# Paired expert weight loads with 16 KB rows, stacked output parts, and a reordered last chunk of the output projection

## The diff under test

Loads from unit 2 on (`JOINED`) are paired: gate with gate, up with up, down with down. A pair goes into two slots that lie side by side as one transfer with rows of 16 KB, issued when both slots are free; where the earliest two free slots are two of the three single ones, it is issued as two loads. The down weights are laid out by partition with `(p c)` in place of `(c p)`, and the turned activations follow. High and low parts of a unit's result are stacked over 128 partitions, so that `sums` has one matmul with 128 rows where it had two with 64. The first load of `x` has 6 of 16 blocks of 128 columns, the second 10. The last output chunk goes tile by tile with the second tile in two halves, and the router's steps are reordered: a square root on ScalarE in place of a power on GpSimd, comparisons by blocks, low parts later.

```diff
+JOINED = 2 * PAIRS
+TOGETHER, SINGLE = ((0, 1), (2, 3), (4, 5), (10, 11), (7, 8), (12, 13)), (6, 9, SLOTS)
+X_FIRST = 6
...
-        wd_rows = exp_w_down[0].rearrange("e (c p) d -> e c p d", p=P)
+        wd_rows = exp_w_down[0].rearrange("e (p c) d -> e p (c d)", c=FC)
...
+        for k in range(JOINED // PAIRS, A + 1):
+            hidden_pairs = [(PAIRS * k + j, PAIRS * k + j + 2) for j in (0, 1, 4, 5)]
+            for n, m in hidden_pairs + ([] if k == A else [(PAIRS * k + j, PAIRS * k + j + 1) for j in (8, 10)]):
+                apart_slots = tuple(sorted(SINGLE, key=lambda s: users[s][-1])[:2])
+                s, r = min(TOGETHER + (apart_slots,), key=lambda sr: max(users[sr[0]][-1], users[sr[1]][-1]))
+                whole = (s, r) in TOGETHER
+                take(n, s, s)
+                take(m, r, s if whole else r)
...
+            def load_joined(n, m, whole):
+
+                eng.wait_ge(S.pair_used, max(before[n], before[m]) + 1)
+                if not whole:
+                    for q in (n, m):
+                        load_pair(LOADS[q][1], LOADS[q][2], slot_of[q], slot_in[slot_of[q]])
+                    return
+                _, e, j = LOADS[n]
+                if j < HID_PAIRS:
+                    src = (wg_rows, wu_rows)[j % 2][ds(e, 1), :, j // 2 * 2 * PW:(j // 2 + 2) * 2 * PW]
+                else:
+                    src = wd_rows[ds(e, 1), :, (j - HID_PAIRS) * D:(j - HID_PAIRS + 2) * D]
+                eng.dma_start(w_both[slot_of[n]][:, :, :, :].rearrange("p s a n -> p (s a n)"), src.rearrange("e p n -> (e p) n")).then_inc(slot_in[slot_of[n]], 16)
...
-            eng.wait_ge(hn_lo_ready, NT * BLOCKS)
+            eng.wait_ge(hn_lo_ready, NT * BLOCKS + 1)
...
             def y_high(U, k):
 
                 eng.wait_ge(U.pair_used, PAIRS * (k + 1) if U is X else used(k, PAIRS))
-                eng.activation(y_hi[:, :, :], ps[:, 3:5, :], ACT.Copy).then_inc(U.y_hi_ready, 1)
+                for i in range(2):
+                    for side in range(2):
+                        eng.activation(y_parts[0:C, i, side, :], ps[side * C:(side + 1) * C, 3 + i, :], ACT.Copy)\
+                           .then_inc(U.y_hi_ready, 1)
...
+            def sums(t, i, bank):
+
+                for side in range(2):
+                    ins = eng.matmul(ps[:, bank + side, :], back[:, t * P:(t + 1) * P], y_parts[:, i, side, :],
+                                     start=True, stop=True)
+                return ins
```

More of the change, by code:

```diff
@@ L392, in first @@
             return isinstance(h, int) and h < 2
-        slot_of, before, landed = [], [], []
+        slot_of, before, landed, signal = [], [], [], []
         queue, users = collections.deque(range(SLOTS)), {}
@@ L403, in build, with take @@
             landed.append(16 * len(users[s]))
+            signal.append(s)
+        joined = []
+        def take(n, s, signalled):
+            before[n] = users[s][-1]
+            users[s].append(n)
+            slot_of[n], signal[n] = s, signalled
+        for n in range(JOINED, len(LOADS)):
+            users[slot_of[n]].remove(n)
+        arrivals = {s: len(ns) for s, ns in users.items()}
+        for k in range(JOINED // PAIRS, A + 1):
[6 more added lines that the diff above has]
+                take(m, r, s if whole else r)
+                for q, at in ((n, s),) if whole else ((n, s), (m, r)):
+                    arrivals[at] += 1
+                for q in (n, m):
+                    landed[q] = 16 * arrivals[signal[q]]
+                joined.append((n, m, whole))
+        for n in range(PAIRS * A + HID_PAIRS, len(LOADS)):
+            s = min(range(SLOTS + 1), key=lambda s: users[s][-1])
+            take(n, s, s)
+            arrivals[s] += 1
+            landed[n] = 16 * arrivals[s]
         def h_part(t, i):
@@ L552, in _ @@
                 load_static(n)
-            for n in range(17, X_AT):
+            for n in range(17, JOINED):
                 load_static(n)
+            for n, m, whole in joined:
+                if n < X_AT:
+                    load_joined(n, m, whole)
             eng.wait_ge(tab_ready, 1)
@@ L720, in _ @@
             eng.wait_ge(cols_ready, 1)
-            for c in range(KC // 2):
+            for c in range(TURNED):
                 xt_high(c)
             hi_half(0)
-            for c in range(KC // 2, TURNED):
-                xt_high(c)
             hi_half(1)
@@ L865, in _, with square, root, high @@
                     hi(OUT0 + m, m % OUT_RING, chunk_use(m % OUT_RING, "out", m // OUT_RING))
-                if q % 4 == 3:
+                if q % 4 == 3 and q + 1 < N_OUT:
                     block_out(q // 4)
+            eng.activation(stat[:, 93:94], stat[:, NH:NH + 1], ACT.Sqrt, scale=-1.0).then_inc(sqrt_set, 1)
+            last, end = BLOCKS - 1, BLOCK // 2
+            def square(t, c0, c1, at):
+                eng.wait_ge(sqrt_set, 1)
+                eng.activation(sq_junk[:, 0:c1 - c0], h_res[:, t, c0:c1], ACT.Square, accum_out=stat[:, at:at + 1]).then_inc(h_sq, 1)
+            def root(t):
+                eng.wait_ge(half_sq, t + 1)
+                eng.activation(stat[:, HRT + t:HRT + t + 1], stat[:, HSQ + BLOCKS * t + last:HSQ + BLOCKS * t + last + 1], ACT.Sqrt,
+                               bias=stat[:, HRS + t:HRS + t + 1], scale=1.0 / D).then_inc(h_root, 1)
+            def high(t, c0, c1):
+                eng.activation(hn_hi[:, t, :, c0 // KC:c1 // KC], h_res[:, t, c0:c1].rearrange("p (q c) -> p c q", c=KC), ACT.Copy)\
+                   .then_inc(hn_hi_ready, 1)
+            eng.wait_ge(h_ready, NT * last + 1)
+            square(0, last * BLOCK, D, HSQ + last)
+            eng.wait_ge(h_sq, NT * last + 1)
+            high(0, last * BLOCK, D)
+            root(0)
+            eng.wait_ge(h_half, 1)
+            square(1, last * BLOCK, D - end, HSB)
+            eng.wait_ge(h_sq, NT * last + 2)
+            high(1, last * BLOCK, D - end)
+            eng.wait_ge(h_half, 2)
+            square(1, D - end, D, HSQ + BLOCKS + last)
+            eng.wait_ge(h_sq, NT * last + 3)
+            root(1)
+            high(1, D - end, D)
             def x_out(n):
@@ L906, in _ @@
                     eng.wait_ge(rt_max, 2)
-                    eng.activation(rt[:, 15, :, 6:11], rt[:, 15, :, 1:6], ACT.Exp).then_inc(rt_exp, 1)
+                    for t in range(NT):
+                        eng.activation(rt[:, 15, t, 6:11], rt[:, 15, t, 1:6], ACT.Exp, scale=stat[:, HRS + t:HRS + t + 1])\
+                           .then_inc(rt_exp, 1)
             for k in range(B):
@@ L1247, in _ @@
                 m = q + OUT_RING
[L1248 to L1252, removed]
+                if q % 4 == 3 and q + 1 < N_OUT:
+                    for t in range(NT):
+                        residual(q // 4, t)
+                if q == N_OUT - 5:
+                    lo(OUT0 + m - 1, (m - 1) % OUT_RING)
+                if m < N_OUT and q != N_OUT - 6:
                     lo(OUT0 + m, m % OUT_RING)
@@ L1258, in _ @@
                         rest(q // 4, t)
-            last = BLOCKS - 1
+            last, end = BLOCKS - 1, BLOCK // 2
             for t in range(NT):
@@ L1263, in _ @@
                 step.done(eng.tensor_reduce(stat[:, HRS + t:HRS + t + 1], sums, AX.X, ALU.add))
[L1264 to L1276, removed]
+                ins = eng.tensor_scalar(stat[:, HRS + t:HRS + t + 1], stat[:, HRS + t:HRS + t + 1], 1.0 / D, EPS, ALU.mult, ALU.add)
+                ins.then_inc(half_sq if t == 0 else dve_step, 1)
+            step.k += 1
+            step.wait()
+            w = rt[:, :, :, :].rearrange("p a b c -> p (a b c)")
+            rows = NT * (NG + 1)
+            more, beaten, v = w[:, 0:16 * rows], w[:, 160:160 + 4 * rows], w[:, 256:256 + 4 * rows]
@@ L1277, in _, with half_residual, half_scaled @@
+            step.mark(eng.memset(more, 0.0))
+            residual(last, 0)
+            def half_residual(i):
+                c0 = last * BLOCK + i * end
+                h = h_res[:, 1, c0:c0 + end]
+                eng.tensor_tensor(h, ps[:, LAST_HALF[i], i * end:(i + 1) * end], h, ALU.add).then_inc(h_half, 1)
+            def half_scaled(i):
                 eng.wait_ge(half_turned, i + 1)
-                eng.tensor_tensor(h_t[:, 1, i * BLOCK // 2:(i + 1) * BLOCK // 2].rearrange("p (i n) -> p i n", i=2),
-                                  ps[:, TURN_HALF[i], i * BLOCK // 2:(i + 1) * BLOCK // 2].rearrange("p (i n) -> p i n", i=2),
+                eng.tensor_tensor(h_t[:, 1, i * end:(i + 1) * end].rearrange("p (i n) -> p i n", i=2),
+                                  ps[:, TURN_HALF[i], i * end:(i + 1) * end].rearrange("p (i n) -> p i n", i=2),
@@ L1286, in _ @@
[L1286 to L1294, removed]
@@ L1295, in _, with half_rest @@
-            step.wait()
[L1296 to L1303, removed]
+            def half_rest(i):
+                c0 = last * BLOCK + i * end
+                qs = slice(c0 // KC, (c0 + end) // KC)
```

(123 more changed lines are left out.)

98 lines of the change are left out of this document (47 added, 51 removed).

## The computation

```python
h = h + jnp.concatenate([lru_out, att_out], axis=-1) @ w_out[l]          # 2048 x 2048
xt = rmsnorm(h, norm2_g[l])
# router: top 1 of 4 groups, then top 2 of its 4 experts -> gate[n, 16]
y = jnp.zeros_like(xt)
for e in range(N_EXPERTS):                                               # 16 experts
    he = jax.nn.silu(xt @ w_gate[e]) * (xt @ w_up[e])                    # 2048 x 512, twice
    y = y + gate[:, e:e + 1] * (he @ w_down[e])                          # 512 x 2048
h = h + y
out = rmsnorm(h, final_norm_g)[:, N_META:]
```

## Where the time went without the edit

| what | value |
|---|---|
| time, median of three | 870.28 us |
| profiled execution, time and span | 869.48 us, 867.7 us |
| TensorE busy | 832.4 us (96%) |
| VectorE, ScalarE busy | 420.1 us, 272.2 us |
| DMA, whole span | 266.42 MB, mean 307 GB/s |
| chain that ended last | PE 81%, DMA 12%, DVE 4% |
| expert loads of 1 MB, issue to landing (median) | gate 17.8 us, up 17.4 us, down 18.9 us |

### Profiler output for the unedited kernel

How to read it: one execution, slowest core, us unless ns; L and a number is a source line. 1 busy time by engine, 2 the same in 40 slices (tenths; PEclk the granted TensorE clock), 3 DMA queues, 4 the chain that set the end, 5 groups by cost and what they waited for, 6 DMA issues and landing times.

```text
span 867.7 us, 12287 instructions
## 1 busy us (share of the span) xinstructions
PE 832.4 (96%) x4920; PEld 546.2 (63%) x4920; DVE 420.1 (48%) x650; ACT 272.2 (31%) x429; POOL 48.3 (6%) x78
## 2 busy tenths in 40 slices
PE   7999999999999999999999999999999999898984
PEld 7999999999999988887443444434443444233331
DVE  5876666677888854656174222322233222312207
ACT  6544444436777643442111111111110111001113
POOL 2200000001332300000000000000000000000000
PEclk9999999999999999999999999999999999999998
DMA  9755555566565488669999999999999999999993
GB/s 251 167 149 144 144 144 144 146 181 177 167 191 154 143 305 333 234 247 389 400 378 401 421 421 420 421 421 422 420 421 421 421 422 421 421 422 420 421 416 139
DMA packets 128064, 266.42 MB, mean 307 GB/s; under 512 B 9635, under 2 KB 93700, under 8 KB 103940
## 3 DMA queue, kind: packets, MB, share of 16 engines
q1 hardware_dynamic: 127810, 265.63, 81.7%
q10 hardware_dynamic: 210, 0.18, 0.1%
HBM read 263.69 MB, written 2.10 MB: 306 GB/s over the span
## 4 chain that ended last, share of the span: by engine, by line
PE 81%; DMA 12%; DVE 4%; ACT 1%; issue 1%; SPq 1%; DVEq 0%; ACTq 0%
PE ps L1900 21%; PE ps L1917 10%; PE ps L1588 9%; PE ps L1583 9%; PE ps L1584 8%; PE ps L1779 7%; DMA w_slot<-in_exp_w_up 6%; PE ps L1927 4%; PE ps L1786 3%; DMA w_slot<-in_exp_w_down 3%; PE ps L1873 2%; DMA raw<-in_w_in 2%; PE ps L1672 1%; PE ps L1650 1%; DVE h_res L1387 1%
## 5 line engine op out<-in xcount | busy, mean ns | idle before, releaser
L1900 PE MATMUL ps<-w_slot,x_t 128*64 128x512 f32 x960 | 239.4, 600 | 5.7 <-DMA w_slot<-in_exp_w_up 5.7
L1583 PE MATMUL ps<-xt_hi,w_hi 128*128 128x272 f32 (+1 forms) x640 | 163.2, 290 | 1.3 <-DVE xt_lo L969 0.7
L1584 PE MATMUL ps<-xt_lo,w_hi 128*128 128x272 f32 (+1 forms) x640 | 159.6, 285 | 0.0
L1900 PEld LDWEIGHTS ps<-w_slot,x_t 128*64 128x64 f32 x960 | 75.5, 136 | 126.0 <-issue 125.3
L960 DVE TENSOR_TENSOR w_lo<-raw,w_hi 128x2048 fp32r<-128x2048 f32 x55 | 125.5, 2285 | 34.1 <-ACT w_hi L698 33.7
L1374 DVE SCALAR_TENSOR_TENSOR h_res<-ps,gates,h_res 128x1024 f32<-128x1024 f32 x60 | 76.8, 1283 | 127.0 <-PE ps L1927 127.0
L698 ACT ACTIVATE w_hi<-raw 128x2048 fp32r<-128x2048 f32 x55 | 105.3, 1915 | 96.0 <-DMA raw<-in_w_in 55.9
L1583 PEld LDWEIGHTS ps<-xt_hi,w_hi 128*128 128x128 f32 x640 | 120.4, 188 | 4.9 <-issue 2.5
L1584 PEld LDWEIGHTS ps<-xt_lo,w_hi 128*128 128x128 f32 x640 | 120.5, 188 | 0.3
L1917 PE MATMUL ps<-w_slot,h_f 128*64 128x512 f32 x424 | 97.7, 605 | 8.1 <-DVE h_f L1406 7.8
L897 ACT ACTIVATE gu_sb<-ps,tok 128x512 f32<-128x512 f32 x16 | 11.0, 688 | 237.2 <-PE ps L1900 237.2
(11 more groups left out here) (281 smaller groups left out, 847.2 us busy)
## 6 DMA issues: line engine op xcount, KB each, us to landing
w_slot<-in_exp_w_gate SPq DMA_DIRECT2D x62, 1024.0 KB, 17.8
w_slot<-in_exp_w_up SPq DMA_DIRECT2D x58, 1024.0 KB, 17.4
w_slot<-in_exp_w_down SPq DMA_DIRECT2D x53, 1024.0 KB, 18.9
raw<-in_w_in SPq DMA_DIRECT2D x39, 1024.0 KB, 5.7
raw<-in_w_out SPq DMA_DIRECT2D x16, 1024.0 KB, 5.0
w_late<-in_exp_w_up SPq DMA_DIRECT2D x6, 1024.0 KB, 17.5
w_late<-in_exp_w_down SPq DMA_DIRECT2D x4, 1024.0 KB, 22.7
w_slot<-in_exp_w_down SPq DMA_DIRECT2D x8, 512.0 KB, 21.2
```

The source lines that it names most:

```text
L1583: eng.matmul(o, w_hi[s][:, k, :], act_hi[:, k, t0:], start=(k == 0), stop=False, skip_group_check=True)
L1584: eng.matmul(o, w_hi[s][:, k, :], act_lo[:, k, t0:], start=False, stop=False, skip_group_check=True)
L1900: ins = eng.matmul(ps[side * C:(side + 1) * C, bank, :], x(2 * j + c), w_slot[slots[side]][:, half, c * F:(c + 1) * F], start=(j + c == 0) ...
```

## On the chip

The edit hardly moved the run time (+0.36%).

The changed kernel takes 873.41 us (median of 11 runs), 870.38 us in the 11 runs of the kernel before beside it: a ratio of 1.0036, with 95% between 1.0026 and 1.0047. It is slower by 0.36%, 3.0 us between the medians. The profiled execution took 874.73 us, its span is 873.0 us.

The account below looks back on a forecast made before the run. The prediction took the stream of expert weights to set the end. Its terms, 6 us less, 3.5 us more and 1.5 us less, gave about 4 us less: 866.0 us, between 859.5 and 871.5 us.

Parts of the forecast that it names:

- What counts is the time of the stream and how often it runs dry.: Where the change acts, the stream of expert weights sets the end; TensorE waits from 700 us, DMA busy at 421 GB/s.
- The sum for the stream: Over the stage's weight stream: 6 us less, 3.5 us more, 1.5 us less, about 4 us less in all.
- Long rows, 6 us less: Expert weight loads: 16 KB rows save 1.6 to 2.1%; 130 of 152 paired loads gain 5.2 to 6.8 us.
- A dry start, 3.5 us more: Start of the stage: paired loads wait for later slots, so the stream runs dry for 3 to 4 us more.
- Router and last chunk, 1.5 us less: Start of the stage: reordered router and last output chunk free slots 1 to 2 us earlier, returning part of the loss.
- The first loads of x: Split of the first load of x into 6 and 10 blocks: counted as nothing.
- Stacked parts shorten TensorE.: Stacked high and low parts of a unit's result shorten TensorE, which has slack later; no size given.
- The slow side, 874 us: Strongest way to be slower: long rows bring no rate, pairs starve the queue by 5 us; slower had chance 0.16.

## Looking back

### Why the prediction was wrong

The prediction said 866.0 us, between 859.5 and 871.5 us, and faster with a chance of 0.62. The kernel takes 873.4 us, 0.36% more than before.

**The main cause** is how TensorE waits, not how much it is sent. Paired, the gate and up weights of two quarters of a unit's hidden product are four 1 MB loads that have to land before the first matmul of the two, where it was two. With every load single, and only TensorE's waits made as coarse as with pairs (four loads for the hidden product, two for the down product), the kernel took 872.9 us against 869.5, 0.41% (0.30 to 0.52) more. That is as much as the whole loss of the change, 0.36% (0.26 to 0.47). With no pairs at all and the rest of the change kept, the loss was gone: 869.9 us against 870.0 (ratio 0.9987, between 0.9968 and 1.0007). In the trace of the changed kernel TensorE had its last wait for weights end at 781.6 us and was then busy or held by its own chain to the end, while the input ended at 848.3 us, only 0.3 us later than before. Before, it waited for weights still at 840.8 us.

**"What counts is the time of the stream and how often it runs dry."** This is the step that failed. It counted only when the last weights arrive, and put nothing down for TensorE having to wait for a larger piece. It took the stream for the bound because the chain ended in a load. But TensorE was almost as long: from 736 us on, where its waits began, they were 0.3 to 1.3 us each, 6.0 us in total. An engine with so little slack becomes the bound when its data come in coarser pieces, even if the last byte is on time. A cue was there: from 500 to 700 us the unit took 27.2 us of TensorE, and 12 loads of 1.05 MB at 421 GB/s take 29.9 us, so TensorE, once late, could make up at most 2.7 us a unit.

**The sum for the stream** was off too. It said 6 us less for long rows, 3.5 us more for a dry start, 1.5 us less for the router and the last chunk: 4 us less. By the ends of the input, from one trace of each kernel, it was 3.1 less, 4.4 more and 1.0 less, together 0.3 us more. So of the 7.4 us between forecast and result some 4.3 us are sizes of these three terms, and the other 3 us, without which the time would have been within the range, are TensorE's. The next three paragraphs take the terms one by one.

**Long rows, 6 us less.** The mechanism was right: a higher rate. The stream ran at 427 GB/s from 560 to 620 us where it had 421, 1.4% with about five in six of the paired loads in long rows (126 of 152, 130 were forecast), near the 1.6 to 2.1% that were forecast for all in long rows. (One of the three rates behind that forecast was read too simply: in the stretch with 370 GB/s 386 of the 3354 packets, a third of the bytes, had rows of 8 KB and not of 2 KB. With these taken out I estimate some 92 ns for a row of 2 KB, and a fixed 8 to 18 ns a row in place of 10 to 13.) The gain was 3.1 us at the end of the input, about half, because the rate was at 426 to 428 GB/s from 560 to 780 us only, 220 us: the start was limited by slots, from 500 to 560 us it was 420 GB/s, and the last loads are single. The fixed cost of a row fits the Trainium skill's "DMA: Bandwidth & Descriptors" (section "Why small descriptors are slow (HBM only)"), which names a fixed overhead per packet in the engine's inner bus on trn2; the four rates here agree in kind, rate divided by busy share is 279, 370, 417 and 423 GB/s with rows of 512 B, mostly 2 KB, 8 KB and mostly 16 KB (the last is 427 / 1.01).

**A dry start, 3.5 us more.** Right in cause and near in size: with the pairs issued as pairs but as two loads with rows of 8 KB, the input ended 4.4 us later than with no pairs (851.4 and 847.0 us). It ate the gain of the long rows. With pairs from unit 4 on instead of unit 2, the dry stretch moved to 480 to 500 us and cost 6.0 us of stream (295 GB/s in place of 421), and the kernel took 875.4 us.

**Router and last chunk, 1.5 us less.** TensorE began the first unit at 399.1 us in place of 400.4 us, 1.2 us earlier, and with no pairs the input ended 1.0 us earlier (847.0 and 848.0 us). The first loads of x, taken as nothing, were not nothing: the first matmul of the projection came 1.9 us later (16.0 and 14.1 us), and the output projection 0.6 us later (293.8 and 293.2 us). None of the gain can be seen in the time: with no pairs the ratio was 0.9987 (0.9968 to 1.0007). Part was given back at the tail, where the last wait for a load ended at 840.7 and 840.9 us in the kernels with no pairs and before, but VectorE's step at the end of the chain began at 862.7 and 862.1 us. The result of a unit is now copied in four pieces of 64 partitions, at the tail 2.45 and 2.85 us on ScalarE and VectorE in place of 1.02 and 1.23 us. I did not test these parts one by one.

**"Stacked parts shorten TensorE."** They didn't. A combining step takes as long from its start to the next matmul either way, 0.66 us before (773.10 to 773.76 us) and 0.65 us after (776.12 to 776.77 us): before, two matmuls with 64 rows each began together and took the time of one.

**The slow side, 874 us**, was near in time, by luck: it had pairs starve the queue by 5 us, which was near (4.4 us), but also had long rows bring no rate, and they did.

How the coarse wait turns into 3 us is shown only in part. Stretches of the changed kernel around its last wait, with the clock in the eighth column of numbers (before the DMA share):

```profile
782.00:787.00 5.00, 5.00 (x17) 1.63 (x13) 0.00 (x0) 0.00 (x0) 0.00 (x0) 0.66 1.00 424
787.00:795.00 8.00, 5.79 (x24) 2.06 (x24) 3.67 (x5) 1.07 (x2) 0.00 (x0) 1.00 0.99 420
795.00:804.00 9.00, 8.97 (x34) 3.35 (x36) 0.00 (x0) 0.10 (x1) 0.00 (x0) 0.81 1.03 433
```

After waiting 2.23 us, until 781.6 us, TensorE ran partly at its lower level, 1.2 of 2.4 GHz (0.66 in the mean of 5 us), and 16 matmuls took 5.36 us where they take 3.67. After the turn of the hidden product the down product took 8.83 us where it takes 7.14. That is 1.7 us each. The kernel before had the second fall too (8.65 us at 788.56), but waits for data followed, until 830.9 and 840.9 us, that took it up. The changed kernel has no wait left to do so. With the coarse waits alone, in the execution profiled, TensorE went on at 779.6 us with the second half of unit 13's hidden product, and no fall followed. The changed kernel is 2.0 us later there and has 3.4 us of falls, less 0.97 us that the other kernel waited once more: 4.4 us, and it is 4.2 us behind at the start of the step that follows the first quarter of unit 14 (807.3 and 803.1 us). The Trainium skill's "TensorE: Matmul & The Clock Gate" (section "Part 1: The HAM clock gate (the "warmup" mystery)") says that "the default state is throttled, and activity releases the throttle"; the trace agrees, 0.66 behind the wait and, after 5 us in which TensorE was busy throughout, 1.00 from 787 us on. Open is why some waits of about 2 us end in a fall and others do not: in the changed kernel those of 2.18 and 2.23 us did and the one of 2.16 us, at 752.16 us, did not; with pairs in units 4 to 11 one of 1.98 us did (24 matmuls took 7.09 us), and with pairs from unit 4 on one of 1.98 us did not (5.39 us). Open is also how much of the 3 us the clock makes up. The profiled execution with the coarse waits alone had no fall, and with 871.1 us shows only part of the loss. The three executions with the highest mean clock were its fastest, which speaks for the clock, but none of the slower ones was profiled, and at one and the same mean clock of 0.992 that kernel took up to 874.6 us and the one with no pairs up to 870.6 us.

### What to carry to other kernels

Before making transfers larger, ask what the consumer must wait for: joining two loads doubles the piece that has to land before its first use, and an engine with only a few microseconds of slack in the last stages then sets the end, though the stream ends on time. A chain that ends in a load does not show that the stream alone is the bound; add up the waits of the consumer over the last stages, 6 us in some 105 us here. A buffer taken two slots at a time also starves the queue where slots come free one by one: take pairs from slots that come free together, and look at the first loads after any switch from single to paired.

### What the runs showed of the hardware

- Rows of 16 KB in the place of most rows of 8 KB raised a stream that was already at a full busy share from 421 to between 426 and 428 GB/s, from 560 to 780 us.
- Two matmuls with 64 rows each, on the two halves of the rows, took as long side by side as one with 128 rows: 0.66 us for a step of four, 0.65 us for a step of two.
- A wait of TensorE of about 2 us was followed by a lower clock in some cases (2.18 and 2.23 us in one execution, 1.98 us in a second, 2.90 us in a third) and not in others (2.16 us in the first, 1.98 and 2.45 us in a fourth). The length of the wait alone did not tell which.
